# Own rows taken from the transposed x instead of from a load, a norm and transposes of their own

## The diff under test

The host lays the tokens for each core in another order: within each tile of 128 tokens, the 16 that belong to the core come first. x_T, x_cols and the two masks follow that order, so each core gets its own x_T and x_cols. The own rows are then columns 0 to 15 of each tile of x_T, and own_T is read from there by ScalarE, with the gain applied, in the first key pass. Their squares are taken and added by GpSimd (31 operations); two matmuls between the passes sum them over the partitions, once as a row that is the same on all partitions and once as a column. The norm isn't applied to hq: the shift is multiplied with sigma (the inverse of the norm) and added by VectorE, and the products of hq are scaled by own_rstd when they are read from PSUM. The load of x_own at the start is gone (the one at the end, for the residual, stays). The loads of the lambda rows, identity, subln and mix move into the second pass, and that of alibi behind the query weights. SiLU of c is taken in four pieces.

```diff
-            act.wait_ge(c_ps, 1)
-            nc.scalar.activation(c_row[:], psA[:], ACT.Silu).then_inc(c_act_ready, 1)
-            for g in range(CH):
-                act.wait_ge(own_T_ps, g + 1)
-                nc.scalar.activation(own_T[:, 4 * g:4 * g + 4, :], bank(psB, g).rearrange("p (k q) -> p k q", k=4), ACT.Copy).then_inc(own_T_ready, 1)
+            for c in range(CH):
+                act.wait_ge(c_ps, c + 1)
+                last = nc.scalar.activation(c_row[:, c * BANK:(c + 1) * BANK], bank(psA, c), ACT.Silu)
+            last.then_inc(c_act_ready, 1)
 
             for k in range(KT):
                 split_wkd_hi(k)
                 round_xT(k)
                 if k % 2 == 0:
                     square_x(k, k // 2)
...
+                nc.scalar.activation(by_tile(own_T[:, k, :]), own_of(k), ACT.Copy, scale=gain[:, k:k + 1]).then_inc(own_T_ready, 1)
...
             def make_hq_hi(k):
-                act.wait_ge(mod_ready, KT + k + 1)
-                if k >= 2:
-                    act.wait_ge(hq_lo_ready, k - 1)
-                nc.scalar.activation(hq_full[k % 2][:], own_T[:, k, :], ACT.Identity, scale=gain[:, k:k + 1], bias=shift[:, k:k + 1]).then_inc(hq_full_ready, 1)
                 act.wait_ge(hq_full_ready, k + 1)
-                nc.scalar.activation(hq[0][:, k, :], hq_full[k % 2][:], ACT.Copy).then_inc(hq_hi_ready, 1)
+                nc.scalar.activation(hq[0][:, k, :], own_T[:, k, :], ACT.Copy).then_inc(hq_hi_ready, 1)
...
+                if k == 1:
+                    act.wait_ge(own_ssq_ps, 1)
+                    nc.scalar.activation(own_stat[:], psB[:, 3 * BANK:3 * BANK + P + 1], ACT.Copy).then_inc(own_ssq_ready, 1)
...
-                if k >= 1:
-                    make_hq_hi(k - 1)
+                if k > KT // 2:
+                    make_hq_hi(2 * k - KT - 2)
+                    make_hq_hi(2 * k - KT - 1)
...
-            dve.wait_ge(own_loaded, 16)
-            nc.vector.scalar_tensor_tensor(out=own_sq[:], in0=own[:], scalar=1.0, in1=own[:], op0=ALU.mult, op1=ALU.mult, accum_out=own_ssq[:]).then_inc(own_ssq_ready, 1)
-            dve.wait_ge(own_rstd_ready, 2)
-            nc.vector.tensor_scalar(own[:], own[:], own_rstd[:], None, ALU.mult).then_inc(own_scaled, 1)
...
+            def shift_hq(k):
...
+                dve.wait_ge(mod_ready, KT + k + 1)
+                nc.vector.scalar_tensor_tensor(out=own_T[:, k, :], in0=sigma[:], scalar=shift[:, k:k + 1], in1=own_T[:, k, :], op0=ALU.mult, op1=ALU.add).then_inc(hq_full_ready, 1)
...
-                if k >= 1:
-                    split_hq_lo(k - 1)
...
+                if k >= KT // 2:
+                    shift_hq(2 * k - KT)
+                    shift_hq(2 * k - KT + 1)
+                if k > KT // 2:
+                    split_hq_lo(2 * k - KT - 2)
+                    split_hq_lo(2 * k - KT - 1)
...
+            for k in range(KT):
+                pool.wait_ge(xT_loaded[k % 3], 16 * (k // 3 + 1))
+                nc.gpsimd.tensor_tensor(by_tile((own_sq[k % 2] if k else own_sum)[:]), own_of(k), own_of(k), ALU.mult).then_inc(own_squared, 1)
+                if k:
+                    pool.wait_ge(own_squared, 2 * k)
+                    nc.gpsimd.tensor_tensor(own_sum[:], own_sum[:], own_sq[k % 2][:], ALU.add).then_inc(own_squared, 1)
...
+            def sum_own():
+
+                pe.wait_ge(own_squared, 2 * KT - 1)
+                pe.wait_ge(k_by_dve, 2)
+                nc.tensor.matmul(psB[:, 3 * BANK:3 * BANK + P], ones[:], own_sum[:], start=True, stop=True)
+                nc.tensor.matmul(psB[:, 3 * BANK + P:3 * BANK + P + 1], own_sum[:], ones[:, 0:1], start=True, stop=True).then_inc(own_ssq_ps, 1)
...
                     elif k == 0 and p == 1:
                         pe.wait_ge(k_by_act if i % 2 == 0 else k_by_dve, i // 2 + 1)
+                        if i == 2:
+                            sum_own()
+                        elif i == 3:
+                            pe.wait_ge(own_ssq_ready, 1)
...
-            pe.wait_ge(ident_loaded, 16)
-            pe.wait_ge(own_scaled, 1)
-            for g in range(CH):
-                for i in range(4):
-                    k = 4 * g + i
-                    last = nc.tensor.transpose(psB[:, k * P:(k + 1) * P], own[:, k * P:(k + 1) * P], ident[:])
-                last.then_inc(own_T_ps, 1)
```

More of the change, by code:

```diff
@@ L175, in build_program @@
     z_rstd = at("z_rstd", 3.46875, [P, 1])
-    own_ssq = at("own_ssq", 3.5, [P, 1])
+    q_scale = at("q_scale", 3.5, [P, 3])
+    one_half = at("one_half", 7, [P, 1])
     own_rstd = at("own_rstd", 3.53125, [P, 1])
@@ L207, in build_program @@
     wkd = [[at(f"wkd_{v}{i}", 12 + 4 * i + 2 * j, [P, BANK], F32R) for j, v in enumerate(("hi", "lo"))] for i in range(2)]
-    own = at("x_own_n", 90, [P, D])
+    own_sum = at("own_sum", 4, [P, P])
+    own_sq = [at(f"own_sq{i}", 4.5 + 0.5 * i, [P, P]) for i in range(2)]
+    sigma = at("own_sigma", 5.5, [P, P])
+    own_stat = at("own_stat", 6, [P, P + 1])
     q_n = at("q_n", 52, [P, D])
     ada = [at(f"ada{i}", 20 + 8 * i, [P, D]) for i in range(4)]
-    lam_rows = at("lam_rows", 106, [P, 4, DK])
+    lam_rows = at("lam_rows", 74, [P, 4, DK])
     wq = [[at(f"wq_{v}{i}", kb + 4 * j, [P, HALF], F32R) for j, v in enumerate(("hi", "lo"))] for i, kb in enumerate((134, 174, 182, 190))]
@@ L216, in build_program @@
     own_T = at("own_T", 52, [P, KT, P])
-    own_sq = at("own_sq", 98, [P, D])
-    hq_full = [at(f"hq_full{i}", 206 + 0.5 * i, [P, P]) for i in range(2)]
     aT = [at(f"attn_T_{v}", 20 + 24 * j, [P, NKT + NKT // 2, JB // 2, P], F32R) for j, v in enumerate(("hi", "lo"))]
@@ L251, in sem @@
         return es.enter_context(nc.semaphore(name))
-    own_loaded, c_loaded, cols_loaded, lam_loaded, subln_loaded = sem("own_loaded"), sem("c_loaded"), sem("cols_loaded"), sem("lam_loaded"), sem("subln_loaded")
+    c_loaded, cols_loaded, lam_loaded, subln_loaded = sem("c_loaded"), sem("cols_loaded"), sem("lam_loaded"), sem("subln_loaded")
     alibi_loaded, ident_loaded = sem("alibi_loaded"), sem("ident_loaded")
@@ L269, in build_program @@
     ones_set, subln_scaled = sem("ones_set"), sem("subln_scaled")
-    own_ssq_ready, own_rstd_ready, own_scaled = sem("own_ssq_ready"), sem("own_rstd_ready"), sem("own_scaled")
-    own_T_ps, own_T_ready, c_ps, c_act_ready = sem("own_T_ps"), sem("own_T_ready"), sem("c_ps"), sem("c_act_ready")
+    own_squared, own_ssq_ps, own_ssq_ready, own_rstd_ready, sigma_ready = sem("own_squared"), sem("own_ssq_ps"), sem("own_ssq_ready"), sem("own_rstd_ready"), sem("sigma_ready")
+    own_T_ready, c_ps, c_act_ready = sem("own_T_ready"), sem("c_ps"), sem("c_act_ready")
     gain_bias_step, lam_dot_ready, lam_exp_ready, neg_lam_ready = sem("gain_bias_step"), sem("lam_dot_ready"), sem("lam_exp_ready"), sem("neg_lam_ready")
@@ L337, in aT_direct_ps, with by_tile, own_of @@
         return bank(psB, 0, 2).rearrange("p (k b q) -> p k b q", k=NKT, b=JB)[:, 0:4 * half + 4, 4 * half:4 * half + 4, :]
+    def by_tile(rows):
+        return rows.rearrange("p (t i) -> p t i", t=NKT)
+    def own_of(k):
+        return by_tile(x_res_T[k][:])[:, :, 0:QJ]
     def map_ps(m):
@@ L425, in load_xT @@
             def load_xT(k):
[L426 to L434, removed]
+                if KT - 5 <= k < KT - 3:
+                    sp.wait_ge(c_ps, CH)
                 if k >= 3:
@@ L531, in _ @@
             sp.dma_start(cols[:].rearrange("p a k -> p (a k)"), cols_in).then_inc(cols_loaded, 16)
-            sp.dma_start(ident[:], ident_in).then_inc(ident_loaded, 16)
-            sp.dma_start(own[:], x_own).then_inc(own_loaded, 16)
             load_ada(0)
@@ L539, in _ @@
             load_wkd(1)
[L540 to L543, removed]
             for k in range(2, KT):
@@ L550, in _ @@
                 load_wkd(KT + k)
-                if k == 4:
-                    sp.dma_start(alibi[:], alibi_in).then_inc(alibi_loaded, 16)
+                if k == 0:
+                    sp.dma_start(lam_rows[:].rearrange("p a k -> p (a k)"), lam_in.broadcast_to((P, 4 * DK))).then_inc(lam_loaded, 16)
+                    sp.dma_start(ident[:], ident_in).then_inc(ident_loaded, 16)
+                if k == 1:
+                    sp.dma_start(subln[:], subln_in).then_inc(subln_loaded, 16)
+                    sp.wait_ge(cols_loaded, 16)
+                    sp.dma_start(mix[:], mix_in).then_inc(cols_loaded, 16)
                 if k == 5:
@@ L570, in _ @@
             load_xs(2)
+            sp.wait_ge(hq_full_ready, KT)
+            sp.dma_start(alibi[:], alibi_in).then_inc(alibi_loaded, 16)
             load_xs(3)
@@ L651, in take_keys @@
                 act.wait_ge(k_done, m + 1)
-                if m < 4:
-                    act.wait_ge(own_T_ready, CH)
-                else:
+                if m >= 4:
                     act.wait_ge(h_lo_ready, KSTEPS)
@@ L718, in follow_gate @@
                     act.wait_ge(g_step, n + 1)
```

(92 more changed lines are left out.)

3 lines of the change are left out of this document (removed).

## What the kernel has to compute

```python
mod = silu(c) @ ada_w + ada_b
shift, scale, gate = split(mod, 3)
h = x * rsqrt(mean(x * x) + EPS) * norm_g * (1 + scale) + shift
q, k, v, g = split(h @ w_in, ...)                    # q scaled by dk ** -0.5
s = q @ k.T - slope * dist, masked where dist < 0    # for both maps of every head
attn = softmax(s_0) - lam * softmax(s_1)
o = rmsnorm(attn @ v, subln_g) * (1 - lam_init) * silu(g)
out = rmsnorm(x + gate * (o @ w_out), final_g)
```

## Baseline

| | |
|---|---|
| time, median of 3 runs | 684.17 us (683.3 to 755.35) |
| profiled execution | 684.33 us, span of the slowest core 682.4 us |
| PE busy (matmul) | 647.6 us, 95% |
| DVE busy | 559.4 us, 82% |
| ACT busy | 364.1 us, 53% |
| POOL busy | 69.3 us, 10% |
| HBM read | 165.03 MB, 243 GB/s over the span |
| first key product | 21.05 us from the start |

### Profiler output for the unedited kernel

The page is one execution under the profiler, slowest core; times in us unless marked ns, Lnnn a source line. Parts: engine busy times, 40 slices in busy tenths (PEclk is TensorE's granted clock), DMA queues, the critical chain, the costliest instruction groups (busy, mean ns, idle before and its releaser), DMA issues.

```text
span 682.4 us, 8873 instructions; the slowest of 8 cores (675.1 to 682.4 us)
## 1 busy us (share of the span) xinstructions
PE 647.6 (95%) x3356; PEld 547.2 (80%) x3356; DVE 559.4 (82%) x637; ACT 364.1 (53%) x457; POOL 69.3 (10%) x48
## 2 busy tenths in 40 slices
PE   6799999999999999999999988999999999999993
PEld 3677787888887766988898887889999999997882
DVE  3688988999997777687877998866689988898975
ACT  2534345555556653757644442365865564477862
POOL 0100000000001000000001310012222223432000
PEclk9999999999999999999999989999999999999998
DMA  8999997999878661766566642547969989947992
GB/s 229 297 328 335 326 339 263 305 339 331 291 244 269 204 221 50 236 209 206 151 178 193 170 170 61 177 163 228 325 201 310 324 299 310 321 180 245 313 349 79
DMA packets 41371, 166.65 MB, mean 244 GB/s; under 512 B 4977, under 2 KB 5105, under 8 KB 30577
## 3 DMA queue, kind: packets, MB, share of 16 engines
q1 hardware_dynamic: 41186, 165.83, 74.8%
q10 hardware_dynamic: 144, 0.26, 0.1%
HBM read 165.03 MB, written 1.05 MB: 243 GB/s over the span
## 4 chain that ended last, share of the span: by engine, by line
PE 50%; DVE 20%; DMA 18%; ACT 5%; issue 4%; SPq 1%; POOL 1%; DVEq 0%; POOLq 0%; ACTq 0%
PE psA L1535 12%; DMA ada<-ada_T 8%; PE psA L1470 8%; PE psA L1391 7%; PE psB L1391 7%; PE psB L1611 5%; PE psA L1409 4%; DMA wg_raw<-w_g 3%; PE psB L1498 2%; DMA lam_rows<-lam_in 2%; DVE wg_lo L954 2%; DVE ada L1125 2%; DMA wv_raw<-w_vo 2%; DVE scores L1062 2%; DVE wo_lo L1044 2%
## 5 line engine op out<-in xcount | busy, mean ns | idle before, releaser
L709 ACT ACTIVATE wg_hi<-wg_raw 128x512 fp32r<-128x512 f32 x64 | 39.8, 627 | 76.4 <-PE psB L1498 61.3
L1125 DVE SCALAR_TENSOR_TENSOR ada<-ada,c_row 128x2048 f32<-128x2048 f32 x32 | 73.2, 2287 | 5.1 <-DMA ada<-ada_T 5.0
L1470 PE MATMUL psA<-hT_hi,q_tilde_hi 128*128 128x384 f32 (+5 forms) x192 | 58.3, 358 | 8.8 <-DVE scores L1062 8.6
L1535 PE MATMUL psA<-attn_T_lo,x_cols_hi 128*128 128x512 f32 x192 | 66.3, 345 | 0.0
L1535 PE MATMUL psA<-attn_T_hi,x_cols_lo 128*128 128x512 f32 x192 | 66.3, 345 | 0.0
L1535 PE MATMUL psA<-attn_T_hi,x_cols_hi 128*128 128x512 f32 x192 | 66.0, 344 | 0.2 <-DVE x_cols_lo L954 0.2
L954 DVE TENSOR_TENSOR wg_lo<-wg_raw,wg_hi 128x512 fp32r<-128x512 f32 x64 | 50.7, 795 | 15.9 <-ACT wg_hi L709 15.8
L1341 POOL TENSOR_TENSOR x_cols_raw<-x_cols_raw,key_rstd 128x1024 f32<-128x1024 f32 x16 | 41.7, 2607 | 152.1 <-DMA x_cols_raw<-x_cols 117.6
L1470 PE MATMUL psA<-hT_lo,q_tilde_hi 128*128 128x384 f32 (+5 forms) x192 | 55.5, 343 | 0.0
L1470 PE MATMUL psA<-hT_hi,q_tilde_lo 128*128 128x384 f32 (+5 forms) x192 | 55.4, 343 | 0.0
L648 ACT ACTIVATE wkd_hi<-wkd_raw 128x512 fp32r<-128x512 f32 x32 | 20.2, 632 | 61.2 <-PE psB L1391 35.7
(11 more groups left out here) (183 smaller groups left out, 1644.1 us busy)
## 6 DMA issues: line engine op xcount, KB each, us to landing
ada<-ada_T SPq DMA_DIRECT2D x32, 1024.0 KB, 14.7
wv_raw<-w_vo SPq DMA_DIRECT2D x32, 1024.0 KB, 8.3
wq_raw<-w_q SPq DMA_DIRECT2D x32, 512.0 KB, 7.5
wg_raw<-w_g SPq DMA_DIRECT2D x64, 256.0 KB, 3.7
ada_gate<-ada_T SPq DMA_DIRECT2D x16, 1024.0 KB, 7.6
xT<-x_T SPq DMA_DIRECT2D x16, 512.0 KB, 15.8
wkd_raw<-w_kd SPq DMA_DIRECT2D x32, 256.0 KB, 12.0
wk<-w_k SPq DMA_DIRECT2D x16, 512.0 KB, 6.6
```

The source lines that it names most:

```text
L709: nc.scalar.activation(wg[e % WG_SPLITS][0][:], wg_raw[e % WG_SLOTS][:], ACT.Copy).then_inc(wg_hi_ready, 1)
L1125: nc.vector.scalar_tensor_tensor(out=ada[n % 4][:], in0=ada[n % 4][:], scalar=1.0, in1=c_row[:], op0=ALU.mult, op1=ALU.mult, accum_out=mod ...
L1470: last = nc.tensor.matmul(psA[:, to:to + c1 - c0], qt[u % 2][a][:, kk, jb * P:(jb + 1) * P], h_slot(2 * u + kk)[b][:, c0:c1], start=(kk == ...
L1535: last = nc.tensor.matmul(psA[:, to + P * jb0:to + P * (4 * half + 4)], xc[d % 2][a][:, kt, :], aT[b][:, attn_row(4 * half, kt), jb0 % 4:4 ...
```

## Timing with the edit

New time over old: 0.9944, so faster.

The change makes the kernel 3.6 us faster: 680.75 us, median of 6 runs (680.22 to 681.94), against 684.38 us for the kernel before in the same session (median of 6). The ratio is 0.9944, with a 95% interval of 0.9929 to 0.996, so the gain is clear of noise and well inside the 2%.

The account below looks back on a forecast made before the run. DMA, TensorE and VectorE run at nearly the same pace in the first key pass, which then ends by its loads. Sum: 684.2 - 4.1 (loads) + 0.8 (between passes) + 1.2 (VectorE's surplus) = 682 us, range 678 to 686.

Parts of the forecast that it names:

- The head: Before the first key pass: own-row preparation goes, so the first key product comes at about 16 us, 5 us earlier.
- So 4 us of the 5 come through: First key pass: it ends by its loads, 1.4 MB less, which at 338 GB/s is 4.1 us.
- own-row part: First key pass: the own rows' share of the 1.4 MB of loads saved, 1.05 MB.
- The wait for the lambda rows: First key pass: VectorE's wait for these rows goes as well; their load is 0.26 MB of the 1.4 saved.
- Between the passes: Between the key passes: TensorE sums the own squares and waits for ScalarE to read them, about 0.8 us lost.
- VectorE's surplus: Second pass: added VectorE work, about 7 us in its second half against about 3 us idle, costs TensorE 1.2 us.
- GpSimd's operations: GpSimd's 31 small operations lie off the path; the strongest opposing case had their reads slow VectorE in the first pass.

## Looking back

### Why the prediction was right in its direction and where its sum missed

The forecast was 682 us, in a range of 678 to 686; measured were 680.75. The main cause of the gain is that the head which prepared the own rows is gone, and with it a load of 1.05 MB: the first key product starts 5.4 us earlier and the first key pass ends 6.6 us earlier. With that one load put back at the head, and nothing reading it, the first key product started 2.2 us later, the first pass ended 3.2 us later, and the changed kernel took 687.17 us, the same as the kernel before on that chip: the whole gain was gone. With the start held back 4.5 us by two VectorE products and no byte more, the first pass ended only 1.3 us later, and it took 685.55 us, 1.6 us under the kernel before, so about half of the gain stayed. At the end of the first pass the bytes count for more than the start: the same load issued behind the first tiles, which left the start alone, made it 2.7 us later. How the time divides between the two is not shown, as that kernel has only one clean execution, of 684.86 us. The forecast named the head and the loads as the cause, but its sum holds two errors that partly cancel.

- **The head.** The forecast put the first key product at 16 us, 5 us earlier, since VectorE and ScalarE no longer prepare the own rows first. Measured: 15.7 us against 21.1 (medians of the cores).
- **"So 4 us of the 5 come through" was the step that failed.** The forecast let the first pass end by its loads alone, 1.4 MB fewer at 338 GB/s, 4.1 us. The pass ended 6.6 us earlier. Its own-row part was sized about right: 3.1 us by that rate, 3.2 measured with the load back at the head, and 2.7 with the load issued behind the first tiles, where it did not delay the start.
- **What that step left out: VectorE reaches its second tile earlier.** VectorE takes its work in program order. Its second product with a tile of ada_w (the adaLN product) started at 23.09 us before and at 15.69 after on the slowest cores, and 6.8 us earlier in the median of the cores. Most of this is the head: VectorE was done with its first tile at 20.95 us before and at 15.77 after. The wait for the lambda rows came on top, 1.70 us on the slowest core, 0.7 in the median (0.9 in a second profile), and 0.4 us for the two products of them. Two runs show what a late second product costs the pass. With the start held back and no byte more it came 4.5 us later, and the pass ended 1.3 us later. With the lambda rows put back at the head it came 3.8 us later, and the pass ended 2.1 us later, of which 0.8 are the 0.26 MB, the size at which they stood in the forecast. VectorE waited 3.5 us for them in that run, longer than in the kernel before, so 2.1 us is not what they cost there.
- **How a late VectorE delays the loads.** SyncE issues all loads in order, and the key weights lie in a ring of three tiles; SyncE can refill one only when VectorE has taken its low part. Up to 110 us SyncE's queue waited 64.6 us for that before and 62.3 after, so the loads also go by VectorE's pace (total, times, longest; kernel before, then after):

```profile
SPq L448 <- DVE wkd_lo L954: 64.6, 16, 5.4
SPq L451 <- DVE wkd_lo L959: 62.3, 17, 5.5
```

  SyncE's issues in the timeline before:

```profile
20.73 1.29 SPq L443 DMA_DIRECT2D ada<-ada_T  x1
26.32 0.33 SPq L448 DMA_DIRECT2D wkd_raw<-w_kd  x1
...
27.47 0.65 SPq L443 DMA_DIRECT2D ada<-ada_T  x1
```

And after:

```profile
17.10 0.43 SPq L446 DMA_DIRECT2D ada<-ada_T  x1
18.92 0.33 SPq L451 DMA_DIRECT2D wkd_raw<-w_kd  x1
...
20.48 0.57 SPq L446 DMA_DIRECT2D ada<-ada_T  x1
```

  These are the fifth tile of ada_w, the fifth of the key weights and the sixth of ada_w. The first is 3.6 us earlier after the change, the second, which stands behind VectorE's second tile, 7.4 us, and the third 7.0 us. In the second pass VectorE doesn't wait for the lambda rows at all.
- **What remains open in the first pass.** 1.4 MB at 338 GB/s are 4.1 us, and a second product 6.8 us late would cost 2.0 us if it costs as much per us as in the run with the late start; both are estimates, and together they make 6.1 of the 6.6 us. The stages are no more exact than that: first passes with the same code ended at 106.9, 106.1 and 108.2 us in three profiles.
- **Between the passes** the forecast took 0.8 us for the two matmuls that sum the own squares and a wait for ScalarE. The gain shrinks by 0.5 us from the end of the first pass to the first query step. The two matmuls hold TensorE for 0.36 us (109.73 to 110.09), and no wait follows: the products of the third of four maps run while ScalarE reads the sums, before the fourth needs their bank of PSUM. Timeline of TensorE after:

```profile
109.28 0.62 PE L1425 MATMUL psA<-hT_hi,wkd_lo 128*128 128x512 f32 x2
109.73 0.38 PE L1405 MATMUL psB<-own_sum,ones 128*128 128x128 f32 x2
109.95 0.28 PE L1406 MATMUL psB<-ones,own_sum 128*128 128x1 f32 x2
110.09 0.72 PE L1425 MATMUL psB<-hT_hi,wkd_hi 128*128 128x512 f32 x2
```

- **VectorE's surplus** in the second pass was forecast to cost TensorE 1.2 us, and does. From first to last query step it takes 61.0 us instead of 59.8. With the 16 additions of the shift cut from 128 columns to one, it took 60.0, where three runs with all of them on that chip took 61.0 to 61.1. The chain of waits after shows where VectorE became the chain, from 152 us to the first query steps (start, length, what):

```profile
154.80 2.22 DVE ada L1125 x2
157.12 1.22 DVE x_square_sum L1008
158.35 0.53 DVE own_T L1133 x2
...
193.52 1.14 DVE wq_lo L959
194.65 1.13 DVE keys_of_map L984
196.19 1.15 DVE wq_lo L959
197.38 1.66 PE psA L1443 x6
```

  In the kernel before, TensorE alone was the chain in that stretch. TensorE doesn't yet stop in the second pass (30.00 of 30 us busy), as VectorE works off its lead there; the bill comes at the query steps.
- **What the forecast didn't have: about 1.9 us are lost behind the first score product.** From there to the last projection the kernel before took 397.5 and 397.65 us in two profiles, the changed one 399.85 and 400.45. Four runs with other edits, which leave this stretch as it is, took 399.35 to 401.1. Its small extra waits differ from core to core; on the slowest they are for low parts of gate weights (2.0 us) and output weights (1.2 us). But with the lambda rows back at the head, and again the same code in this stretch, it took 397.65. So the loss is not in all executions of that code. What makes it is open; no run here isolates it. One candidate was not tested: each core now reads an x_T and an x_cols of its own, where before all read the same. In the first pass it shows no cost in rate: up to 106 us the cores moved 310 to 319 GB/s before and 306 to 320 after.

Together: 6.6 won, 0.5 and 1.2 given back, 4.9 left at the first score product, and 3.0 at the last projection, beside 3.6 in the timed runs, which go by the slowest core. The forecast, with 2.1 us of gain, had 2.5 us too little in the first pass, 0.3 too much between the passes, and lacked the 1.9 us behind. That it came within 1.3 us of the time is in part luck.

The Trainium skill, page "HBM Reference", section "Specifications (TRN2)", puts the share of HBM bandwidth of a core at about 358 GB/s when both cores of a pair stream. The rows of the first pass agree in kind: at a DMA share of 1 they show 326 to 338 GB/s on a core.

The changed kernel lets GpSimd read SBUF while VectorE splits x. VectorE's operation that makes hT_lo from two tiles takes 1308 ns in the mean after, against 1282 before, so 32 of them take 0.8 us more; in the first pass alone the sums of two tiles of squares rise from 1219 to 1381 ns, 1.1 us for seven. The Trainium skill, page "SBUF — State Buffer", section "Summary: rules for kernel authors", says that a VectorE operation with two SBUF inputs and a GpSimd one that reads SBUF block each other, and advises to place the one that is off the critical path accordingly. The trace agrees: GpSimd's product of own rows at 30.36 us takes 0.40 us, and the same at 42.41 us takes 1.46, where such a sum on VectorE (1.22 us) had started 0.01 us before it:

```profile
30.36 0.40 POOL L1360 TENSOR_TENSOR own_sq<-xT 128x128 f32<-128x128 f32 x1 [4.18 <-DMA xT<-x_T]
...
42.40 1.22 DVE L1008 TENSOR_TENSOR x_square_sum<-x_square_sum,x_squares 128x1024 f32<-128x1024 f32 x1
42.41 1.46 POOL L1360 TENSOR_TENSOR own_sq<-xT 128x128 f32<-128x128 f32 x1 [5.07 <-DMA xT<-x_T]
```

The forecast took GpSimd's operations to lie off the path; no run leaves them out alone, so what they cost the time is not shown.

### What to carry to other kernels

Where a stage is paced by its loads, count its bytes, and then look for the waits that hold the queue issuing them: when an engine that works in order frees the tiles, whatever makes it late at its second tile makes later loads late too. With a load of 0.26 MB put in front of that tile the first pass here ended 2.1 us later, where its bytes are 0.8 us. Work moved onto an engine that is at 94% in a stage (28.30 of 30 us) was paid one stage further on, when its lead was used up; read the idle time of both. And 6.6 us won at one stage are not 6.6 us at the end: compare the stages up to the last.

### What the runs showed of the hardware that was not expected

GpSimd's power of a 128x128 tile took 21.06 us, where its multiplication and addition of a scalar on a tile of the same size took 0.45 us. Both rows, with the three scalings of a 128x1 column ahead of them (POOL in the timeline after):

```profile
111.95 4.29 POOL L1368 TENSOR_SCALAR q_scale<-own_rstd 128x1 f32<-128x1 f32 x3
...
116.32 0.45 POOL L1369 TENSOR_SCALAR own_stat<-own_stat 128x128 f32<-128x128 f32 x1
...
116.85 21.06 POOL L1371 TENSOR_TENSOR own_sigma<-own_stat,one_half 128x128 f32<-128x128 f32 x1
```

The spans of GpSimd in a profile are rough, but the power took 21.06 us in five more of the profiles too. It ends at 137.91 us, and the first operation that needs it starts at 151.7, so it costs nothing; the first use moved three key steps of 5.4 us forward would wait for it, by estimate. The power of one column took 0.95 us. A second point: before, the first key product started between 20.6 and 22.2 us on the eight cores (20.8 to 21.3 in a second profile), with the load of 1.05 MB put back at the head between 17.3 and 18.8, and after between 15.6 and 15.9. With the start set by a load of 8 KB and SiLU instead of by 1.05 MB, the cores start together.
